# Two prompt units for three key pages, and value steps and projection tiles spread over the last keys and the tail of the attention

### Which function is being tuned?

```python
def diff_scores_values(q, qpos, k, v, kpos, slopes, lam):
    s = jnp.einsum('bqhcd,bkhcd->bhcqk', q, k) * (HEAD_DIM ** -0.5)   # 8 heads, 2 maps, 64 wide
    dist = qpos[:, None] - kpos[None, :]
    s = jnp.where(dist >= 0, s - slopes[:, None, None] * dist, NEG)
    p = jax.nn.softmax(s, axis=-1)
    a = p[:, :, 0] - lam * p[:, :, 1]
    return jnp.einsum('bhqk,bkhe->bqhe', a, v)                        # values 128 wide per head
...
    o = rmsnorm(o, subln_g) * (1.0 - lam_init)
    return o.reshape(b, t, V_WIDTH) @ w_o                             # 1024 x 1024
```

### What does the change do?

Prompt units now go two to three key pages, so they last 48 pages instead of 32. Value steps of quad 0 begin at unit 26, with six of them beside units 26 to 31, each loaded as four value pages and then two key pages; turning the prompt's outputs moves into units 27 to 30. The other three steps of quad 0 and all of quad 1 stand among the projection's tiles. Once all keys are turned, the key ring is a third place for value steps. The prompt's turned outputs lie in another buffer (`xhat`), so the key ring stays whole; `dist`, which the prompt's biases are made from, is placed where the first four heads' query weights were and is loaded when those four are done.

```diff
-        tbuf = RG(16384, 2048).rearrange("p (b c n) -> p b c n", b=2, c=2)
-        aT = RG(18432, 1024).rearrange("p (b n) -> p b n", b=2)
-        biash = RG(19456, 1792).rearrange("p (b n) -> p b n", b=2)
-        dist = RG(21248, 896)
+        tbuf = RG(19456, 2048).rearrange("p (b c n) -> p b c n", b=2, c=2)
+        aT = RG(21504, 1024).rearrange("p (b n) -> p b n", b=2)
+        biash = RG(16384, 1792).rearrange("p (b n) -> p b n", b=2)
+        dist = RG(18176, 896)
         ktk = RG(14336, 2048).rearrange("p (b d) -> p b d", b=2)
         kp = [[RG(4096 + 1024 * (2 * b + j), 1024).rearrange("p (h n) -> p h n", h=NH) for j in range(2)] for b in range(2)]
         kring = WK(0, 4096).rearrange("p (b d) -> p b d", b=4)
         vring = RG(16384, 8192).rearrange("p (b d) -> p b d", b=8)
+        def value_place(n):
+            return n % 2 if n < NPAGE else (n - 6) % 3
+        def value_loads(n):
+            return 64 * sum(value_place(q) == value_place(n) for q in range(n + 1))
+        def value_page(n, j):
+            b = value_place(n)
+            return kring[:, j, :] if b == 2 else vring[:, 4 * b + j, :]
...
-        oT = WK(0, KD * SEQ).rearrange("p (k t) -> p k t", k=KD)
+        oT = xhat[:, 0:4, :].rearrange("p i (k t) -> p i k t", k=KD)
...
-        WO_BANKS = (4, 5, 0, 1)
+        WO_BANKS = (6, 0, 1, 4)
         PROMPT_SCORES, PROMPT_OUT, TURNED = (2, 3), 6, 7
         N_UNITS = NSEQ // 2 * NPAGE
         LAG = 2
-        FIRST_VALUES = 2 * NPAGE + LAG + 1
-        QUAD0_VALUED = FIRST_VALUES + NPAGE
+        PROMPT_PAGES = 3 * len(UNITS) // 2
+        FIRST_VALUES = PROMPT_PAGES // 2 + 2
+        FIRST_O = FIRST_VALUES + 1
+        def prompt_at(page):
+            if page >= PROMPT_PAGES:
+                return len(UNITS) + page - PROMPT_PAGES
+            return 2 * (page // 3) + page % 3 if page % 3 < 2 else None
+        def prompt_steps(n):
+            return min(len(UNITS), sum(prompt_at(page) is not None for page in range(2 * n + 2)))
...
-                    u = 2 * n + j
-                    if u + 1 < len(UNITS):
+                    u = prompt_at(2 * n + j)
+                    if u is not None and u + 1 < len(UNITS):
                         scores(u + 1)
                     if n < N_UNITS:
                         page_turned(2 * n + j)
@@ -476,7 +500,8 @@
                             if pair > 0 and p == 4:
                                 pe.wait_ge(sem("aTd"), at("aTd", pair))
                         mm = page_scores(n - 1, range(4 * j, 4 * j + 4))
-                    prompt_after(u)
+                    if u is not None:
...
+            def prompt_turned(k):
+                if k == 0:
+                    pe.wait_ge(sem("xh_o"), at("xh_o", 4))
+                if k == 1:
+                    pe.wait_ge(sem("aTd"), at("aTd", 3))
+                if k >= 2:
+                    pe.wait_ge(sem(f"ev{k % 2}_o"), at(f"ev{k % 2}_o", k // 2))
+                for i in range(4):
+                    mm = pe.transpose(ps[6 + k % 2][:, 128 * i:128 * i + 128], otok[:, i, 128 * k:128 * k + 128], ident)
+                mm.then_inc(sem("t_o"), 1)
...
-                if 0 <= n - FIRST_VALUES <= NPAGE:
+                if 0 <= n - FIRST_VALUES < 6:
                     values_step(0, n - FIRST_VALUES)
-                if n == QUAD0_VALUED + 2:
-                    quad_turned(0)
-            turn_pe(pe, "o", otok, 4, dec=False, turn=TURN_O)
-            pair_turned(3)
-            wait_turned(pe, "o", dec=False)
...
+            wait_turned(pe, "o", dec=False)
+            pe.wait_ge(sem("w_o0"), at("w_o0", 16))
+            wo_product(0)
+            values_step(0, 6)
+            pair_turned(3)
+            values_step(0, 7)
+            values_step(0, NPAGE)
+            pe.wait_ge(sem("w_o1"), at("w_o1", 16))
+            wo_product(1)
+            wo_product(2)
             values_step(1, 0)
+            quad_turned(0)
             values_step(1, 1)
-            for c in range(2):
-                pe.wait_ge(sem(f"w_o{c}"), at(f"w_o{c}", 16))
-            for p in range(2, NPAGE):
-                wo_product(p - 2)
+            wo_product(3)
+            for p in (2, 4):
                 values_step(1, p)
-            values_step(1, NPAGE)
+                values_step(1, p + 1)
+                wo_product(p // 2 + 3)
+            for p in range(6, NPAGE + 1):
+                values_step(1, p)
             wo_product(6)
             quad_turned(1)
             wo_product(7)
...
+            sp.wait_ge(sem("q_mm"), at("q_mm", NH // 2))
+            sp.dma_start(dist, a["c_dist"]).then_inc(sem("dist_in"), 16)
             sp.wait_ge(sem("q_mm"), at("q_mm", NH))
-            sp.dma_start(dist, a["c_dist"]).then_inc(sem("dist_in"), 16)
...
             def values_in(n):
-                if n - 1 > 0:
+                if n == NPAGE:
+                    sp.wait_ge(sem("kturned"), at("kturned", NSEQ * NPAGE))
+                elif n > NPAGE:
+                    sp.wait_ge(sem("pv_mm"), at("pv_mm", n - 2))
+                elif n - 1 > 0:
                     sp.wait_ge(sem("pv_mm"), at("pv_mm", n - 1))
                 for j in range(4):
                     entry = NSEQ * NPAGE + 4 * n + j
-                    page_in(cvv, vring[:, 4 * (n % 2) + j, :], slice(entry, entry + 1), sem(f"vpage{n % 2}"))
-            key_groups(1, 9)
+                    page_in(cvv, value_page(n, j), slice(entry, entry + 1), sem(f"vpage{value_place(n)}"))
+            def page(g):
+                sp.wait_ge(sem("kturned"), at("kturned", g - 3))
+                page_in(ck, kring[:, g % 4, :], slice(g, g + 1), sem(f"kpage{g % 4}"))
+            wo = a["attn_w_o"][0].rearrange("(k p) n -> p k n", p=128)
+            def projection(c):
+                sp.dma_start(RG(4096 * c, 4096).rearrange("p (k n) -> p k n", k=KD), wo[:, :, 512 * c:512 * c + 512]).then_inc(sem(f"w_o{c}"), 16)
+            key_groups(1, PROMPT_PAGES // 4 + 1)
             sp.wait_ge(sem("prompt_done"), at("prompt_done", 1))
-            values_in(0)
-            values_in(1)
-            key_groups(9, 11)
-            for g in range(11, 16):
-                for q in (2 * (g - 11), 2 * (g - 11) + 1):
-                    if q < NPAGE:
-                        values_in(q + 2)
-                key_groups(g, g + 1)
-            wo = a["attn_w_o"][0].rearrange("(k p) n -> p k n", p=128)
-            for c in (0, 1):
-                if c == 1:
-                    sp.wait_ge(sem("dec_scores"), at("dec_scores", N_UNITS))
-                sp.dma_start(RG(4096 * c, 4096).rearrange("p (k n) -> p k n", k=KD), wo[:, :, 512 * c:512 * c + 512]).then_inc(sem(f"w_o{c}"), 16)
-            for n in range(10, 16):
+            for n in range(6):
+                values_in(n)
+                for g in range(2):
+                    page(PROMPT_PAGES + 4 + 2 * n + g)
+            projection(0)
+            values_in(6)
+            values_in(7)
+            sp.wait_ge(sem("dec_scores"), at("dec_scores", N_UNITS))
+            projection(1)
+            for n in range(8, 16):
                 values_in(n)
...
```

More of the change, by code:

```diff
@@ L418, in turn_weights @@
                     pe.wait_ge(sem("aT"), at("aT", u))
-                if u == 2 * (NPAGE + LAG + 1):
-                    pe.wait_ge(sem("aTd"), at("aTd", 1))
+                for pair in range(2):
+                    if u == prompt_steps(NPAGE * (pair + 1) + LAG):
+                        pe.wait_ge(sem("aTd"), at("aTd", pair + 1))
                 for b in range(i + 1):
@@ L478, in unit @@
                         mm = page_scores(n - 1, range(4 * j, 4 * j + 4))
-                    prompt_after(u)
+                    if u is not None:
+                        prompt_after(u)
                 if n:
@@ L495, in pair_turned @@
                     pe.wait_ge(sem("aTd"), at("aTd", pair))
[L496 to L499, removed]
+                if pair < 3:
+                    pe.wait_ge(sem("aT"), at("aT", prompt_steps(NPAGE * (pair + 1) + LAG)))
                 if pair == 3:
-                    pe.wait_ge(sem("odec"), at("odec", 1))
+                    wait_turned(pe, "o", dec=False)
                 for kk in range(NPAGE):
@@ L515, in values_step @@
                 if p < NPAGE:
-                    pe.wait_ge(sem(f"vpage{p % 2}"), at(f"vpage{p % 2}", 64 * (4 * quad + p // 2 + 1)))
+                    step = NPAGE * quad + p
+                    pe.wait_ge(sem(f"vpage{value_place(step)}"), at(f"vpage{value_place(step)}", value_loads(step)))
                 for c in range(2):
@@ L519, in values_step @@
                         if p < NPAGE:
-                            mm = pe.matmul(ps[2 + c][32 * j:32 * j + 32, :], aTd(quad, p)[:, 32 * j:32 * j + 32], vring[:, 4 * (p % 2) + j, 512 * c:512 * c + 512], start=(p == 0), stop=False)
+                            mm = pe.matmul(ps[2 + c][32 * j:32 * j + 32, :], aTd(quad, p)[:, 32 * j:32 * j + 32], value_page(step, j)[:, 512 * c:512 * c + 512], start=(p == 0), stop=False)
```

(77 more changed lines are left out.)

### What does the profiler show before the change?

One profiled execution on the slowest core, in us unless ns is written; L12 is line 12 of the kernel. 1 busy time (PEld: TensorE's weight loads), 2 busy tenths in 40 slices (PEclk: granted clock), 3 DMA queues, 4 the chain that ended last, 5 costly groups with the idle time before them and its releaser, 6 DMA issues.

```text
span 1402.5 us, 16279 instructions
## 1 busy us (share of the span) xinstructions
PE 1225.8 (87%) x6066; PEld 750.1 (53%) x6066; DVE 475.7 (34%) x1087; ACT 281.3 (20%) x728; POOL 129.3 (9%) x107
## 2 busy tenths in 40 slices
PE   5999979989999936999989998787899789999970
PEld 4888444734444415854767776555634634444430
DVE  3799541231122125001017765312203412112115
ACT  4024341100111113000115665111210200111112
POOL 0101500031000020000011110000000031000003
PEclk9999999879999977999999999888999699999995
DMA  9504550604999975001214445787676716999915
GB/s 317 205 15 105 168 179 0 238 13 147 366 370 369 317 263 207 0 15 48 80 55 154 137 122 178 285 324 288 202 271 225 258 46 217 374 370 368 350 60 206
DMA packets 139656, 277.47 MB, mean 198 GB/s; under 512 B 7415, under 2 KB 85432, under 8 KB 139558
## 3 DMA queue, kind: packets, MB, share of 16 engines
q1 hardware_dynamic: 126518, 231.77, 48.2%
q0 software_dynamic: 8160, 26.78, 5.3%
q10 hardware_dynamic: 4896, 17.83, 3.1%
HBM read 241.81 MB, written 35.41 MB: 198 GB/s over the span
## 4 chain that ended last, share of the span: by engine, by line
PE 78%; DVE 6%; DMA 6%; issue 4%; ACT 2%; POOL 2%; SPq 2%; POOLq 0%; ACTq 0%; DVEq 0%
PE banks L1118 18%; PE banks L1160 16%; PE banks L1178 8%; PE banks L1075 4%; PE banks L368 4%; PE banks L448 4%; PE banks L456 4%; PE banks L555 4%; DMA work<-in_cache_k 2%; PE banks L1150 2%; PE banks L1656 2%; PE banks L1129 2%; PE banks L1021 2%; PE banks L520 2%; POOL owner L1600 1%
## 5 line engine op out<-in xcount | busy, mean ns | idle before, releaser
L1160 PE MATMUL banks<-ring,work 128*128 128x512 f32 x512 | 226.9, 596 | 5.9 <-DVE work L1389 5.9
L1118 PE MATMUL banks<-xT,ring 128*128 128x272 f32 x768 | 179.6, 394 | 0.8 <-DVE xT L1044 0.8
L1160 PEld LDWEIGHTS banks<-ring,work 128*128 128x128 f32 x512 | 97.6, 191 | 128.3 <-issue 128.3
L1118 PEld LDWEIGHTS banks<-xT,ring 128*128 128x128 f32 x768 | 145.3, 191 | 30.5 <-DVE xT L1044 1.0
L1389 DVE TENSOR_TENSOR work<-banks,par 128x512 f32<-128x512 f32 x64 | 41.2, 686 | 255.5 <-PE banks L1150 255.5
L1178 PE MATMUL banks<-ring,work 128*128 128x512 f32 x256 | 115.6, 594 | 2.0 <-ACT work L1246 2.0
L448 PE MATMUL banks<-con,work 128*128 128x128 f32 x512 | 76.0, 296 | 32.4 <-DMA work<-in_cache_k 30.4
L1834 DVE SCALAR_TENSOR_TENSOR xhat<-work,par,xhat 128x512 f32<-128x512 f32 x120 | 91.1, 809 | 1.6
L448 PEld LDWEIGHTS banks<-con,work 128*128 128x128 f32 x512 | 60.3, 151 | 58.5 <-DMA work<-in_cache_k 34.3
L456 PE MATMUL banks<-ring 128*64 128x128 f32 x1024 | 73.8, 290 | 0.0
L1178 PEld LDWEIGHTS banks<-ring,work 128*128 128x128 f32 x256 | 46.1, 190 | 48.8 <-issue 45.9
(11 more groups left out here) (256 smaller groups left out, 1359.2 us busy)
## 6 DMA issues: line engine op xcount, KB each, us to landing
ring<-in_moe_w_gate SPq DMA_DIRECT2D x34, 1024.0 KB, 8.4
ring<-in_moe_w_up SPq DMA_DIRECT2D x34, 1024.0 KB, 11.0
ring<-in_moe_w_down SPq DMA_DIRECT2D x34, 1024.0 KB, 13.2
work<-in_cache_k SPq DMA_DIRECT2D x64, 512.0 KB, 3.8
ring<-in_cache_v SPq DMA_DIRECT2D x64, 512.0 KB, 5.3
y_rows<-work ACTq DMA_DIRECT2D x34, 512.0 KB, 6.9
ring<-in_conv_w_pw SPq DMA_DIRECT2D x8, 1024.0 KB, 13.4
ring<-in_w_kv SPq DMA_DIRECT2D x4, 2048.0 KB, 10.1
```

The costliest lines, as they stand in the source:

```text
L1118: mm = pe.matmul(ps[b + c][:, 0:HTOK], w, x[:, k, HTOK * c:HTOK * c + HTOK], start=(k == 0), stop=(k == KD - 1))
L1160: mm = pe.matmul(ps[2 + par_][:, :], xgT[:, k, :], gu[:, k, :], start=(k == 0), stop=(k == KD - 1))
```

### What were the times without the change?

| | |
|---|---|
| time, median of 3 runs | 1401.61 us (1400.88 to 1401.88) |
| profiled execution | 1404.37 us, span 1402.5 us |
| TensorE busy | 1225.8 us (87% of the span) |
| the last query tile ends, by the chain | 728.8 us |
| first key page turned | 736.5 us |
| last prompt output (L431) ends, by the chain | 865.1 us |
| the last key page's turning begins | 992 us |
| last sampled row of the projection (L1064) ends | 1085.9 us |
| TensorE idle until a key page landed, 736 to 1090 us | 30.4 us in 5 waits |
| pages copied from the cache | 128 of 512 KB, and two projection weights of 2048 KB |

### What was expected?

TensorE was to bound the prompt and the tail, loads the stretch between. Keys ending near 960 us and 88 us behind them put the projection's end near 1050 instead of 1085.9 us: 36 us less, 1366 us, between 1354 and 1381.

### What happened to the run time?

New time over old: 0.9757, so faster.

The changed kernel takes 1369.84 us (median of 4 runs, 1366.61 to 1370.45) against 1401.74 us: a ratio of 0.9757, 95% interval 0.9731 to 0.9782, 32 us less. The profiled execution took 1370.45 us. Lines of the changed kernel: L472 turns a key page, L480 scores it, L544 and L546 are value steps, L587 the projection's tiles, L1126 its sampled rows, L565 the turning of the prompt's outputs, L527 the turning of a pair's weights.

A forecast was written before the change was run, and what follows sets the result against it.

The forecast's parts named there:

- What bounds it: Attention stage: TensorE bounds it while prompt units run; from about 897 us the DMA brings 44 MB in about 119 us.
- 1.4 us for each of six units and 4 us at the first: Value steps beside keys: 8.5 us of loading against 7.1 us of TensorE a unit, plus some 4 us at the first.
- Keys end near 960 us: End of the stretch with value steps beside key pages: all keys were to end near 960 us.
- 897: End of the prompt: about 897 us, from 16 more pages at 2.05 us, less an earlier start.
- 370 to 377 GB/s: Loads after the prompt: the DMA rate at which 44 MB of key pages, value pages and weights take about 119 us.
- Behind the last key 88 us: Tail behind the keys: eight tiles at 7.06 us, 12 steps at 1.85 us and about 8 us more, 88 us.
- 11.4 us of loads against 10.8 us of work: Tail: two value steps' loads, 11.4 us, just fit beside one tile and two steps, 10.8 us.
- 5 us from the earlier distance table: Before the first key page: table load and first bias, 3.28 and 2.47 us, leave the chain, about 5 us gained.
- The way to the other side: Value loads keep waiting, 288 GB/s, 34 us more; half clock on two tiles, 14 us more: 1414 us; 2% chance of slower.

### Why was the prediction right?

**Main cause.** In the attention layer TensorE stood idle or at the lower clock while cached pages came, and now does so less: over the same matmuls its idle time is 17.8 instead of 40.1 us and its busy time 302.2 instead of 309.9 us, together 30 of the profile's 34 us (2 us lie ahead of the first key page, 1.7 us behind the projection). 20 us of it are idle time of the stretch where value steps run beside key pages. Three parts of the change bring it, about 10 us each, and the spacing of the prompt units up to 9 us; they overlap, and the sum is more than the whole. The load order (one step's four value pages, then two key pages) put alone into the old kernel took 11 us off by the ratio of the timed runs; loading two steps' values ahead of four keys in the new one cost 22 us, with TensorE waiting 30.6 instead of 11.5 us for keys. Turning the prompt's outputs inside the stretch where loads set the pace: put back behind the last key, 10.5 us more, while that stretch stayed 68 us long. And the third place for value steps: with two places the kernel took 12 us more, with 7.8 us of idle time in a tail that now has 0.3. Each kernel's interval is about 3.5 us to either side, so the sizes are rough, but none of these intervals touches that of the kernel it is compared with. One part was not tested alone: three of the first quad's nine value steps moved from beside the keys to the tail. Their 12 pages at 339 GB/s are 18.6 us of loading, against 5.6 us of TensorE's work put into the tail; by this estimate it may be worth as much as the others, and its share stays open.

**What bounds it: right, the idle time in part by luck.** The forecast took the stretch with value loads as bound by loads and the rest as TensorE-bound. Idle time there was forecast at 1.4 us for each of six units and 4 us at the first, 12.4 us, and 12.2 us were measured: 4.0 us at the first page, and then one wait for two units (3.8 and 3.1 us) where one a unit was forecast. But a unit took 9.3 us (half of 18.55) instead of 8.5. The idle time came out as forecast because TensorE's part of a unit took 7.7 us instead of 7.1, part of it at half the clock.

**Keys end near 960 us: 9 us too early.** They were scored at 969.2 us. The prompt ended at 900.7 us instead of 897: 16 more pages took 37.5 us, not 32.8, in part since a second pair's softmax now stalls the prompt too (13.27 of 15 us busy), with a turn and scores at half the clock behind it. The rest is the rate: the forecast took 370 to 377 GB/s from the loads behind the attention, and two units' 12 pages took 18.55 us, 339 GB/s. The transfers themselves were not slower. While loads followed one another they moved 413 GB/s (914 to 919 us); but the engine that issues them waited 21.3 us, in 4 waits, for value steps to leave their places, and from 920 to 923 us the DMA moved 19 GB/s. The forecast let loads run without such waits. The Trainium skill, "DMA: Bandwidth & Descriptors", section "Specifications", puts the limit of memory for a core at about 358 GB/s, as half of what two cores share; the trace of this one core goes above it with 413, so the measurement decides.

**Behind the last key 88 us: measured 84.5.** Eight tiles at 7.06, twelve steps at 1.85, 3.63 for the sampled rows and 1.93 for the last pair are 84.2 us; the forecast had put 8 us where 5.6 us stand, and its own terms add up to 86.7 us. It set 11.4 us of loads against 10.8 us of work and said that they just fit; they did, with 0.3 us of idle time. The third place for value pages was not named as a term, though the fit rests on it.

**5 us from the earlier distance table: missed, 2 us.** The table's load did leave the chain, but the first key page is sent only when the last query is done (its place holds the queries' input), and lands at 734.6 us, 3.64 us after its issue. From the last query's end to the first turn it is 4.4 us instead of 7.7; the last query ended at 730.2 instead of 728.8 us, and between 727.9 and 731.9 us in the runs with parts of the change taken out. The first page was turned at 734.6 instead of 736.5 us. The forecast's 897 us for the end of the prompt had taken off only 1 us for an earlier start, not 5.

**The way to the other side** (value loads keep waiting for places, 288 GB/s, half the clock on two tiles, 1414 us) came only in its first step and in part: the loads did wait for places, with 338 GB/s over the stretch. All tiles took 6.87 to 7.07 us. Half the clock came back only after waits: a page's turn took 1.97 us right behind a wait, and 1.02 us later on. The Trainium skill, "TensorE: Matmul & The Clock Gate", "Part 1: The HAM clock gate (the "warmup" mystery)", says that the throttled state is the default and that activity releases it; the trace agrees.

Keys 9 us late and a tail 3.5 us shorter end the projection at 1053.7 us. The forecast's 960 and 88 us make 1048, and it wrote 1050. The kernel took 1369.84 us for a forecast of 1366: two errors of 9 and 3.5 us the opposite way, so that the end lay nearer than the keys did, which is luck too.

### What carries over to other kernels?

Where several kinds of loads share a queue, send them in the order and in the amounts in which one turn of the consumer takes them; a load that waits for its place holds up all that stand behind it. Put work that needs no new data into the stretch where the loads set the pace, where it was free here, and give loads behind it one more place than the consumer takes at once. Take the rate for a sum from a stretch whose loads wait for places as the new ones will, not from one where they follow each other: here pages of one size came at 413 GB/s without such a wait and at 339 with it. Whether a third place beside the keys would close that gap was not tried.

### What did the runs show that was not expected?

Spreading the prompt's units, two to three key pages, was thought to matter only by when the values begin. With one unit beside each key page again and the value steps where they are, the kernel took 9 us more by the ratios: at the end of the prompt, from 863 to 874 us, VectorE had the scaling of the outputs and a pair's softmax at once and TensorE waited for it, and half the clock followed until about 886 us. Moving the value steps of that kernel seven units earlier then made it no slower (ratio 0.9794 against 0.9822; the intervals overlap).
